# Running the GLA mixer of a token stream beside the other stream's expert gathers

## What was changed

All 48 blocks of both layers become one sequence of 192 slots, each of four rows (a quarter block). The order of the blocks stays: layer 0 prompt, layer 0 sample, layer 1 prompt, layer 1 sample. The GLA mixer is written once per stream, as a Python generator per engine that yields the slot in which its next piece is due; each engine's loop runs its own piece after that slot's rows. The prompt's GLA starts at slot 32 (the sample's layer-0 blocks follow, to slot 95), and its layer-1 queries at slot 64. The sample's GLA starts at slot 96, and its queries at slot 124; its layer-1 blocks begin at slot 128. The sixteen slabs of GLA weights are read once for each stream, as are the eight layer-1 query slabs; all go through two 1 MB buffers. The ring has 10 rows instead of 12, and the GLA buffers are laid into the freed space and into other tiles. PSUM banks 4 to 7 are handed out in turn to the GLA's pieces.

The shared constants, and the loops of the engines around the slots:

```diff
-RS, DS = 12, 8
+RS, DS = 10, 8
-NSTEP = len(PARTS) * NB
+NBLK = DEPTH * NB
+NSLOT = len(PARTS) * NBLK
+WIDTH, TILES, FIRST = (TP, TS), (1, 2), (0, 1)
+BASE = (4 * PH, 4 * NB)
+ITEMS = ([("wq0", h) for h in range(PH)] + [("gla0", j) for j in range(16)] + [("wq1", h) for h in range(PH)]
+         + [("gla1", j) for j in range(16)] + [("wq2", h) for h in range(PH)])
+def v_slot(s, i):
+    return 9 + (i + 1) // 2 if s else 9 + i
+class Slots:
+    def __init__(self, steps):
+        self.steps = steps
+        self.due = next(steps, None)
+    def run(self, slot):
+        while self.due is not None and self.due <= slot:
+            self.due = next(self.steps, None)
...
+            for m, (kind, j) in enumerate(ITEMS):
+                if m == 1:
+                    sp.wait_ge(sem("rg_out_mm"), C)
+                elif m >= 2:
+                    wait_item(m - 2)
...
+                sp.dma_start(w_flat[m % 2], source).then_inc(w_in[m % 2], 16)
...
-            gathers(0)
-            gathers(1)
+            for b in range(NBLK):
+                pool.wait_ge(sem("idx_ready"), b + 1)
+                rows = idx[b % 4]
+                for j in range(TOPK):
+                    n = b * TOPK + j
+                    if n >= RS:
+                        pool.wait_ge(row_free, n - RS + 1)
...
+                slots = Slots(beside())
+                for step in range(NSLOT):
+                    b, i = divmod(step, len(PARTS))
+                    for j in (4 * i, 4 * i + 2):
+                        pair(b * TOPK + j)
...
+                    if step % 32 == 31:
+                        turn(step // 32)
+                    slots.run(step)
```

TensorE's pieces of the GLA and of the layer-1 queries. `take` hands out a PSUM bank once its use four before is done; `columns` is one 128-wide projection of eight chunks:

```diff
+            def gla(s):
+                n, at, nt = WIDTH[s], BASE[s], TILES[s]
...
+                yield at + 1
+                pe.wait_ge(sem("added"), (1, 3)[s])
+                pe.wait_ge(sem("s_ev0" if s == 0 else "s_ev1"), 2 * PH)
+                sum_squares(2)
+                yield at + 4
...
+                q_and_k(0)
+                yield at + 5
+                for i in range(4):
+                    decay(i)
+                q_and_k(1)
+                yield at + 6
+                for i in range(4, 8):
+                    decay(i)
+                q_and_k(2)
+                for slot in (7, 8):
+                    yield at + slot
+                    q_and_k(2 * slot - 11)
+                    q_and_k(2 * slot - 10)
...
+                yield at + 15
+                updates(1)
+                gate(0)
+                yield at + 16
+                outputs(0)
+                gate(1)
+                yield at + 17
+                head_norm(0)
+                outputs(1)
+                updates(2)
+                yield at + 18
+                head_norm(1)
+                gate(2)
+                outputs(2)
+                updates(3)
...
+                for i in range(C):
+                    yield at + 21 + i // 2
+                    pe.wait_ge(gs("og_ready"), HEADS + past("og_ready"))
+                    columns(f"out{i}", i, 12 + i // 2, oT[s], gs("out_mm"))
...
+            def late_queries(s):
+                n, q = WIDTH[s], str(s + 1)
+                for h in range(PH):
+                    start = BASE[s] + (32 if s == 0 else 28) + 3 * h
+                    yield start
...
+            def beside():
+                for s in range(2):
+                    yield from gla(s)
+                    yield from late_queries(s)
```

VectorE's loop. `SELECT` says in which slot a block is chosen: one block ahead, two blocks ahead, or in the last slots before the block itself begins:

```diff
+        SELECT = {(b, 1): b + 1 for b in list(range(1, PH)) + list(range(NB + PH + 2, NB + 2 * PH))}
+        SELECT.update({(b, 1): b + 2 for b in list(range(PH, NB + PH - 2)) + list(range(NB + 2 * PH, NBLK - 2))})
+        SELECT.update({(PH - 1, 2): PH + 1, (NB + 2 * PH - 1, 2): NB + 2 * PH + 1,
+                       (NB + PH - 1, 2): NB + PH, (NB + PH, 2): NB + PH + 1, (NB + PH + 1, 1): NB + PH + 2})
...
+                def finish(step):
+                    weigh(step)
+                    at = divmod(step, len(PARTS))
+                    if at in SELECT:
+                        if at[1] == 3:
+                            row_tops(SELECT[at])
+                        choose(SELECT[at])
+                    slots.run(step)
...
+                for step in range(NSLOT):
+                    b, i = divmod(step, len(PARTS))
+                    q = b % 4
+                    for k in range(4):
+                        dot(4 * step + k)
+                        if k == 0 and held is not None:
+                            finish(held)
+                        if k == 2 and (b, i) in SELECT and i < 3:
+                            row_tops(SELECT[b, i])
```

More of the change, by code:

```diff
@@ L67 @@
     SEQ += [("rg_in", _j)] + [("ada", next(_ada)) for _ in range(4)]
-SEQ += [("rg_out", _j) for _j in range(4)] + [("gla_in", _j) for _j in range(12)]
-SEQ += [("gla_out", _j) for _j in range(4)]
+SEQ += [("rg_out", _j) for _j in range(4)]
 PLACE = {item: k for k, item in enumerate(SEQ)}
@@ new lines, with n_updates, psum_uses @@
+ITEM_AT = {item: m for m, item in enumerate(ITEMS)}
+def v_slot(s, i):
+    return 9 + (i + 1) // 2 if s else 9 + i
+def n_updates(s):
+    return 6 if s else 4
+def psum_uses(s):
+    at = {1: ["ss2"], 4: ["z", "qk0"], 5: ["la0", "la1", "la2", "la3", "qk1"], 6: ["la4", "la5", "la6", "la7", "qk2"],
+          7: ["qk3", "qk4"], 8: ["qk5", "qk6"], 9: ["qk7"], 10: [], 11: [], 12: [], 13: []}
+    for i in range(HEADS * TILES[s]):
+        at[v_slot(s, i)].append(f"v{i}")
+    at[12] += [f"kt{i}" for i in range(2 * TILES[s])]
+    at[13] += [f"att{i}" for i in range(TILES[s])]
+    u = [[f"u{h}.{i}" for i in range(n_updates(s))] for h in range(HEADS)]
+    two = {k: [[f"{k}{h}.{i}" for i in range(2)] for h in range(HEADS)] for k in "go"}
+    at[14] = u[0]
+    at[15] = u[1] + two["g"][0]
+    at[16] = two["o"][0] + two["g"][1]
+    at[17] = ["oss0"] + two["o"][1] + u[2]
+    at[18] = ["oss1"] + two["g"][2] + two["o"][2] + u[3]
+    at[19] = ["oss2"] + two["g"][3] + two["o"][3]
+    at[20] = ["oss3"]
+    for n in range(C):
+        at.setdefault(21 + n // 2, []).append(f"out{n}")
+    at[26] = ["ss3"]
+    at[28] = [f"rt{i}" for i in range(2 * TILES[s])]
+    return [name for slot in sorted(at) for name in at[slot]]
@@ new lines, in use_kind, with done_after @@
+def use_kind(name):
+    return name.rstrip("0123456789.")
+def done_after(s, n):
+    kind = use_kind(USES[s][n])
+    count = sum(use_kind(name) == kind for name in USES[s][:n + 1])
+    return DONE_BY[kind], (2 * count if kind == "o" else count) + s * BY_PROMPT[DONE_BY[kind]]
+class Slots:
[5 more added lines that the diff above has]
+            self.due = next(self.steps, None)
@@ L187, in build @@
         work = sb("work", [P, 2 * NK])
-        wz = work[:, :].rearrange("p (c n) -> p c n", c=C)
+        hseg = [cols(area[:, 0:C * TP], TP), cols(area[:, C * TP:C * T], TS)]
+        zT = [gap[0:2 * RANK, 0:n] for n in WIDTH]
+        wz = gap[:, 256:512].rearrange("p (c n) -> p c n", c=C)
+        xtok_of = [xtok[:, 0:D], xtok[:, D:3 * D]]
+        wal = [xtok_of[0][0:2 * RANK, :], area[0:2 * RANK, 0:D]]
+        s_room, p_room = slabs[:, 2 * PH * NK:6 * PH * NK], slabs[:, 0:2 * PH * NK]
+        la = [area[:, C * TP:C * TP + 1024], xtok_of[1]]
+        labs = [area[:, C * TP + 1024:C * TP + 2048], keys[:, :]]
+        bc = [keys[:, 0:1024], s_room[:, 0:2048]]
+        kin = [keys[:, 1024:2048], s_room[:, 2048:4096]]
+        qk = [p_room[:, 0:1024], slabs[:, 3 * C * SW:4 * C * SW]]
+        vtok = [p_room[:, 1024:2048].rearrange("p (t v) -> p t v", t=1),
+                spare[:, 2048:4096].rearrange("p (t v) -> p t v", t=2)]
+        kst_tok = [xtok_of[0].rearrange("p (d t f) -> p d t f", d=2, t=1),
+                   slabs[:, 3 * C * SW:4 * C * SW].rearrange("p (d t f) -> p d t f", d=2, t=2)]
+        state = [[spare[:, 2048 + i * 1024:3072 + i * 1024].rearrange("p (d n v) -> p d n v", d=2, n=2)
+                  for i in range(2)],
+                 [room.rearrange("p (d n v) -> p d n v", d=2, n=4) for room in (kin[1], labs[1])]]
+        oT = [cols(bc[s], WIDTH[s]) for s in range(2)]
+        silu_g = [[p_room[:, i * 256:(i + 1) * 256].rearrange("p (v t) -> p v t", v=2) for i in range(2)],
+                  [area[:, i * 512:(i + 1) * 512].rearrange("p (v t) -> p v t", v=2) for i in range(2)]]
+        attm = [qT_room[:, 0:512] for qT_room in (area[:, 5888:6400], area[:, 0:512])]
+        att2 = [[gap[:, 256:768]], [area[:, 5888:6400], gap[:, 256:768]]]
+        att2 = [[a.rearrange("p (h i) -> p h i", h=HEADS) for a in two] for two in att2]
+        osq = [[gap[:, 0:n], area[:, 6400:6400 + n]] for n in WIDTH]
         flag = sb("flag", [P, 1])
-        cand, cand2 = sd[:, 0:TOPK * TOPK], rstd[:, 0:TOPK * TOPK]
+        cand, cand2 = small[:, 512:512 + TOPK * TOPK], sb("cand2", [P, TOPK * TOPK])
         v12 = sb("v12", [P, 2, TOPK])
@@ L262, in stream, with wait_item @@
                     sp.dma_start(slab_flat[SLOT[k]], w[n]).then_inc(slab_in[SLOT[k]], 16)
```

(220 more changed lines are left out.)

1011 lines of the change are left out of this document (543 added, 468 removed).

## What the kernel has to compute

```python
for l in range(DEPTH):                       # DEPTH = 2
    hp = pre_mod(xp, norm1_g[l], mod_p[0], mod_p[1])
    hs = pre_mod(xs, norm1_g[l], mod_s[0], mod_s[1])
    if l % 2 == 0:                           # layer 0: RG-LRU
        op, st = rglru_mixer(hp, p, zeros);  os_, _ = rglru_mixer(hs, p, state_rglru[:, j])
    else:                                    # layer 1: GLA; the sample runs in column-major grid order
        op, st = gla_mixer(hp, p, zeros);    os_, _ = gla_mixer_grid(hs, p, state_gla[:, j], rows)
    xp = xp + mod_p[2] * op
    xs = xs + mod_s[2] * os_
    xp = xp + mod_p[5] * peer(pre_mod(xp, norm2_g[l], mod_p[3], mod_p[4]), *pp)
    xs = xs + mod_s[5] * peer(pre_mod(xs, norm2_g[l], mod_s[3], mod_s[4]), *pp)

def peer(xm, wq, k1, k2, u_tab, v_tab):      # 8 heads, 16 experts of 16384 per token and head
    q = (xt @ wq).reshape(T, 8, 2, 128)
    v1, i1 = top_k(q[:, :, 0] . k1, 16);  v2, i2 = top_k(q[:, :, 1] . k2, 16)
    sc, pos = top_k(all 256 sums v1 + v2, 16);  eid = the pair's expert;  gate = softmax(sc)
    act = gelu(einsum('td,thkd->thk', xb, u_tab[eid]))
    return einsum('thk,thkd->td', gate * act, v_tab[eid])

def gla_mixer(xm, p, s0):                    # 4 heads, dk 128, dv 256, chunks of 64 tokens
    q, k, v, g, z = split(xm @ w_in);  log_a = log_sigmoid(z @ w_al + b_al) / 16
    # per direction: attention inside a chunk, a state handed from chunk to chunk
    out = (silu(g) * rmsnorm_per_head(o_fwd + o_bwd) * norm_g) @ w_out
```

## Baseline

| | before |
|---|---|
| time, median of 3 | 2603.51 us (2602.6 to 2612.2) |
| the profiled execution | 2601.08 us, span 2599.3 us |
| busy PE / DVE / ACT / POOL | 69% / 59% / 23% / 34% of the span |
| mean DMA rate | 352 GB/s, 913.65 MB |
| rows gathered | 768, 805.36 MB |
| chain that ended last | DMA 48%, PE 34%, DVE 11%, ACT 3% |

### Its profile

How to read it: one execution, slowest core, us unless ns; L and a number is a source line. 1 busy time by engine, 2 the same in 40 slices (tenths; PEclk the granted TensorE clock), 3 DMA queues, 4 the chain that set the end, 5 groups by cost and what they waited for, 6 DMA issues and landing times.

```text
span 2599.3 us, 26585 instructions
## 1 busy us (share of the span) xinstructions
PE 1797.4 (69%) x9628; PEld 805.3 (31%) x9628; DVE 1544.1 (59%) x3910; ACT 589.2 (23%) x1531; POOL 887.0 (34%) x775
## 2 busy tenths in 40 slices
PE   5999868666555565654699999676665555755565
PEld 2555523222111121111247665232221111211112
DVE  2234657667676766765432436666686767767654
ACT  2261312222212121121242113112222122221211
POOL 0000345453544434443200003454535444354441
PEclk8999888887877767687789998898877786777767
DMA  7883699999999999999722117999999999999995
GB/s 286 324 334 128 281 421 421 421 421 403 398 421 421 421 407 378 421 421 421 301 70 97 61 50 290 421 421 421 421 389 412 421 421 421 400 421 421 422 421 209
DMA packets 132466, 913.65 MB, mean 352 GB/s; under 512 B 18640, under 2 KB 21072, under 8 KB 21744
## 3 DMA queue, kind: packets, MB, share of 16 engines
q0 software_dynamic: 110592, 805.36, 74.7%
q1 hardware_dynamic: 15408, 101.20, 10.0%
q10 hardware_dynamic: 6336, 5.39, 0.7%
HBM read 909.26 MB, written 2.63 MB: 351 GB/s over the span
## 4 chain that ended last, share of the span: by engine, by line
DMA 48%; PE 34%; DVE 11%; ACT 3%; issue 3%; ACTq 1%; POOL 1%; POOLq 0%; DVEq 0%; SPq 0%
DMA arena<-in_peer_uv,idx 47%; PE psum L747 12%; PE psum L662 9%; DVE arena L1118 5%; PE psum L702 2%; ACT diag L474 2%; PE psum L869 2%; PE psum L764 1%; PE psum L627 1%; PE psum L649 1%; PE psum L735 1%; PE psum L947 1%; PE psum L808 1%; ACTq L340 1%; PE psum L686 1%
## 5 line engine op out<-in xcount | busy, mean ns | idle before, releaser
L747 PE MATMUL psum<-arena,diag 64*64 64x512 f32 x6144 | 1029.2, 824 | 717.3 <-ACT diag L474 717.2
L316 POOL DMA_INDIRECT arena<-in_peer_uv,idx x768 | 883.0, 1150 | 1662.1 <-PE psum L747 850.8
L1118 DVE SCALAR_TENSOR_TENSOR arena<-arena,xtok 128x1024 f32<-128x1024 f32 x768 | 928.9, 1225 | 625.6 <-DMA arena<-in_peer_uv,idx 614.9
L747 PEld LDWEIGHTS psum<-arena,diag 64*64 64x64 f32 x6144 | 325.9, 184 | 1380.6 <-issue 1380.1
L467 ACT ACTIVATE gelu<-dots 128x4 f32<-128x4 f32 x192 | 39.5, 206 | 1161.9 <-DVE arena L1118 1161.8
L474 ACT ACTIVATE diag<-ident,wts 128x64 f32<-128x64 f32 x768 | 204.2, 336 | 372.0 <-DVE wts L1128 372.0
L662 PE MATMUL psum<-arena,slabs 128*128 128x384 f32 x672 | 229.3, 501 | 10.3 <-DVE arena L1223 6.5
L662 PEld LDWEIGHTS psum<-arena,slabs 128*128 128x128 f32 x672 | 130.4, 196 | 103.7 <-issue 17.6
L702 PE MATMUL psum<-area 128*128 128x384 f32 (+1 forms) x256 | 88.0, 494 | 3.6 <-ACT area L372 3.6
L702 PE MATMUL psum<-area,slabs 128*128 128x384 f32 (+1 forms) x256 | 83.8, 475 | 1.1 <-ACT slabs L429 1.1
L702 PEld LDWEIGHTS psum<-area 128*128 128x128 f32 x256 | 50.0, 204 | 48.3 <-issue 23.5
(11 more groups left out here) (207 smaller groups left out, 1422.4 us busy)
## 6 DMA issues: line engine op xcount, KB each, us to landing
slabs<-in_ada_w SPq DMA_DIRECT2D x33, 1024.0 KB, 7.9
arena<-in_peer_uv,idx POOLq DMA_INDIRECT x768, 15.6
slabs<-in_gla_w_in SPq DMA_DIRECT2D x12, 1024.0 KB, 4.8
keys<-in_ada_w SPq DMA_DIRECT2D x8, 1024.0 KB, 7.9
area<-in_peer_wq SPq DMA_DIRECT2D x8, 1024.0 KB, 9.3
slabs<-in_peer_wq SPq DMA_DIRECT2D x8, 1024.0 KB, 9.2
area<-in_ada_w SPq DMA_DIRECT2D x7, 1024.0 KB, 7.0
slabs<-in_rg_w_in SPq DMA_DIRECT2D x5, 1024.0 KB, 10.9
```

The lines of the kernel that those rows point to most:

```text
L316: pool.indirect_dma_start(row[n % RS], None, rows_of, bass.IndirectOffsetOnAxis(ap=rows[:, j:j + 1], axis=0)).then_inc(row_in[n % RS], 16)
L747: mm = pe.matmul(acc[i][o:o + HALF, half * 512:(half + 1) * 512], diag[(j + k) % DS][a:a + HALF, :], row[(n + k) % RS][a:a + HALF, D + hal ...
L1118: ins = dve.scalar_tensor_tensor(row[n % RS][:, 0:D], row[n % RS][:, 0:D], 1.0, xtok[:, t * D:(t + 1) * D], ALU.mult, ALU.mult, accum_out= ...
```

## On the chip

Faster: a run takes 1.7% less time than it did.

| | before | changed |
|---|---|---|
| time, median of 4 | 2605.93 us | 2563.63 us (2556.62 to 2566.29) |
| ratio | 1 | 0.9831, 95% interval 0.9802 to 0.9859 |
| profiled execution | span 2599.3 us | span 2562.0 us |
| bytes moved | 913.65 MB | 940.29 MB |

The kernel became 1.7% faster, about 42 us; 2450 us had been forecast.

A forecast was written before the change was run, and what follows sets the result against it. The prediction took row gathers to bound the PEER stretches (DMA share 1.01, 418 GB/s), with a mostly-PE chain between layers. From 2601 us, minus 313 plus 107 gave 2395; 55 us for queues made 2450, range 2395 to 2540.

The forecast's parts named there:

- The gap between the layers goes: Between layer 0's last rows and layer 1's first pair: GLA work moves beside gathers, so 313 us go.
- Second reads of weights come back: Full gather stretches: the gap's 20 MB plus 25 MB of GLA and query slabs read again add 107 us.
- The size of a piece: PE's projections in GLA slots: 256 columns take about 3.5 us, estimated from 5.2 us for 384 columns.
- The allowance for queues served in order: GLA slots: engine work beyond about 10 us of gathers costs 2 us per 28 sample slots, little for prompt: 55 us.
- The strongest way to the other side: Ten-row ring: GLA pieces ahead of pairs starve gathers, 4 us in each of 56 slots, 2619 us; slower given 0.07.

## Afterwards

### Why the prediction was wrong

The forecast was 2450 us, between 2395 and 2540, and 90% for faster. The direction came true, the size did not: 2563.63 us, a gain of 42 us where about 150 had been forecast. Transfers that run below 421 GB/s, the rate of full stretches, are called starved here, for the stretch's length times 1 - rate/421. What is left of the gap's 253 us of starved transfers, after 63 us for 26.6 MB more and 154 us of new starving in other slots, is 36 us; between the two profiled spans there are 37.

**The gap between the layers goes (313 us).** It did. In the changed kernel gathers run from 279 to 2519 us without that hole. Its worth was a little less than forecast: 313 us less the 48 us for the gap's own 20 MB made 265 us, where transfers had starved for 253 us.

**Second reads of weights come back (25 MB, and 20 MB that had been in the gap; 107 us).** The bytes were right: 26.6 MB more were moved. Their price was not uniform. With seven eighths of the sample's GLA and query weights left out, 52 us of transfers at that rate, the kernel took 17 to 20 us less, because many of them fall into slots where transfers had room: eight slots with sample projections took 92 us instead of 93, and eight with its updates and outputs took 169 us as before.

**The size of a piece.** A projection of 256 columns was put at about 3.5 us by scaling; in the slot read from the trace two of them took 7.07 us. Right there.

**The allowance for queues served in order (2 us for each of 28 sample slots, little for the prompt: 55 us).** This is the step that failed. Outside the gap, transfers starved 30 us before and 184 us after, so the term was about 154 us and not 55. That is 99 of the 114 us by which the forecast missed; the gap's smaller worth is 12 more. The allowance laid each engine's work for a slot (four rows) beside 10 us of gathers and took what stuck out. It did not ask in which order the engines need each other within one slot.

**The main cause of the small gain** is a handoff inside one slot, in both directions. VectorE's piece of a slot (state updates, gating) waited for products that TensorE makes at the end of the same slot, and it stood ahead of three of the four dots that TensorE's next pairs need. So TensorE's piece and VectorE's piece ran one after the other: in one slot 18.3 us of TensorE and 11.3 us of VectorE made 30.5 us, with VectorE idle 19.18 us, TensorE 10.36 us, and the gathers without a free row for 25.96 us. With those pieces of VectorE one slot later, one gate projection of TensorE ahead of the updates of its slot, and the same work, the kernel took 2504.69 us, 0.957 of the kernel before instead of 0.983. That is some 60 us, a little over half of the 114 us; the starved time of the prompt's slots fell from 32 us to 2, the sample's from 67 to 38.

**The rest of the miss** is spread. Of the sample's GLA slots 38 us of starving are left with VectorE one slot later; most of it goes with TensorE's own work, busy 100 us in seven slots whose rows the gathers bring in 70. The other tile ends starved 47 us instead of 21. The ring of ten rows explains about two fifths of that rise: the kernel before with ten rows instead of twelve lost 18 us, almost wholly at tile ends, and starved 32 us in those same slots. Slots 127 to 135, where the sample's layer 1 begins, starved 29 us instead of 6. The chain of waits there shows ScalarE and TensorE doing the tile's end (the sums copied out at L532, PSUM cleared at L1194, the tile turned at L1227) and a query (L1136) in one slot, ahead of the next pairs (start us, us, what; changed kernel; pieces under 0.1 us left out):

```profile
1856.27 1.95 ACT slabs L532 x2
1858.26 6.80 PE psum L1194 x8
1865.06 7.02 PE psum L1227 x32
1872.08 8.84 PE psum L1136 x32
1880.92 1.95 PE psum L1205 x16
```

That is 24.6 us between one slot's last pair and the next slot's first, with rows held all the while. This was read from the trace and not tried by itself.

**The strongest way to the other side** was that pieces of GLA ahead of a pair hold rows until the gathers starve, at 4 us in each of 56 slots. The mechanism was there, but not everywhere: most projection slots ran near the rate of the transfers (eight slots with sample projections starved 1 us in all), and the starving sat in the slots with a handoff and at tile ends.

The Trainium skill, "Perfetto Trace Analysis", section Optimization Strategy, says that kernels whose most-contended engine changes over time may gain from interleaving those regimes. The trace agrees as far as it goes: 1.7% as written, 4.3% with VectorE's states and gating one slot later.

### What to carry to other kernels

When a stage is laid beside another in fixed slots, adding up each engine's work per slot gives only a lower bound. Follow one round from engine to engine: if A's slot piece waits for B's piece of the same slot and B's next work waits for something queued behind A's piece, the slot costs the sum of the two, though both show idle time. Put the consumer's piece one slot after the producer's, and check what else then waits for it; starved time per stretch, length times (1 - rate / full rate), tells in one table where a removed gap has gone.

### What the runs showed of the hardware

Row gathers and weight loads together never moved more than 421 to 422 GB/s in any of the 40 slices of each run, at a DMA share of 1.01; that rate served as the yardstick above.

In the two GLA stretches TensorE's granted clock was higher once its queue had fewer holes: 0.80 in the prompt's stretch of the changed kernel, with TensorE busy 66 of 109 us, and 0.90 in the same slots with VectorE's pieces one slot later, busy 60 of 85 us; for the sample's slots 0.83 and 0.89. It is no rule: where the sample's layer 1 starts, the changed kernel had 0.75 with TensorE busy 86 of 123 us. All these are means of stretches that lie between its two levels, 1.2 and 2.4 GHz.

A change of ScalarE's function table took 1.28 us. With VectorE one slot later it stood in the chain of waits in five of seven sample GLA slots; one of them (timeline):

```profile
1614.16 0.38 ACT L611 ACTIVATE slabs<-psum 128x256 f32<-128x256 f32 x1
1614.56 1.28 ACT L768 ACT_TABLE_LOAD   x1
1615.85 0.21 ACT L768 ACTIVATE gelu<-dots 128x4 f32<-128x4 f32 x1
```

The Trainium skill, "ScalarE: Activation LUTs", section What ACT_TABLE_LOAD costs, has about 1283 ns for the load and about 2.66 us for a whole switch with its drain. The load agrees; of the drain nothing is seen in this switch, as the copy ahead of it ends 0.02 us before the load and gelu starts 0.01 us after it.
